# Keeping the rounded weights in device memory between chunks of a fused decoder layer

### What is the reference?

```python
h = _rmsnorm(x, norm1_g) * (1.0 + sc1) + sh1
b_gate, c_gate, xa, q, k, v, ga, gb = jnp.split(h @ w_in, cuts, axis=-1)
uc, new_conv = _causal_conv(c_gate * xa, conv_buf, conv_w)          # width 3
ya = (b_gate * uc) @ w_conv_out
o, k_state, v_state = attend(q, k, v, attn_sinks.reshape(N_KV_HEADS, GROUP))   # window 128
yb = o @ w_attn_out
mixed = jax.nn.sigmoid(ga) * ya + jax.nn.sigmoid(gb) * yb
x = x + g1 * (mixed @ w_mix_out)

h2 = _rmsnorm(x, norm2_g) * (1.0 + sc2) + sh2
a, val = jnp.split(h2 @ w_up, 2, axis=-1)
ac, new_ffn = _causal_conv(a, ffn_buf, ffn_conv_w)
x = x + g2 * ((jax.nn.gelu(ac, approximate=False) * val) @ w_down)
```

### What was edited?

Each piece of chunk 0, except those of w_ada, is written from the ring to an internal bf16 tensor in device memory after it has landed. The write of piece k-3 is issued ahead of load k, or earlier in that order if load k overwrites it, on the same POOL queue. Load k now also waits until the writes of the pieces that it overwrites have landed. The loads of chunks 1 and 2 read these bf16 tensors, without conversion, after a wait for the write of the same piece. The tiles, the ring, the order of the loads and all other engines' programs are unchanged.

```diff
+def kept_as(key):
+    return None if key[0] in ("adaT", "adaG") else (key[0],) + key[2:]
+
+COPIED = [k for k, key in enumerate(LOADS) if kept_as(key) and key[1] == 0]
+COPY_LANDED = {k: 16 * sum(len(pieces_of(i)) for i in COPIED if i % NW == k % NW and i <= k) for k in COPIED}
+COPY_AFTER = 3
...
+    kept = {kept_as(LOADS[k]): nc.dram_tensor("kept_" + "_".join(str(i) for i in kept_as(LOADS[k])), [128, size_of(LOADS[k])], BF16,
+                                              kind="Internal").ap() for k in COPIED}
...
             todo = list(range(len(UNITS)))
+            to_copy = list(COPIED)
+
+            def copy_back(k):
+
+                e.wait_ge(S["d_w%d" % (k % NW)], LANDED[k])
+                for a, b in pieces_of(k):
+                    e.dma_start(out=kept[kept_as(LOADS[k])][:, a:b], in_=ring[:, RING_AT[k] + a:RING_AT[k] + b]).then_inc(S["d_b%d" % (k % NW)], 16)
+
             for k, key in enumerate(LOADS):
...
                 for i in RING_OVER[k]:
                     name, cnt = table.get(("free", i), ("pe_ada", 1))
                     e.wait_ge(S[name], cnt)
-                src = source(key)
+                while to_copy and (to_copy[0] <= k - COPY_AFTER or to_copy[0] in RING_OVER[k]):
+                    copy_back(to_copy.pop(0))
+                for i in RING_OVER[k]:
+                    if i in COPY_LANDED:
+                        e.wait_ge(S["d_b%d" % (i % NW)], COPY_LANDED[i])
+                if kept_as(key) and key[1] > 0:
+                    first = KOF[(key[0], 0) + key[2:]]
+                    e.wait_ge(S["d_b%d" % (first % NW)], COPY_LANDED[first])
+                    src = kept[kept_as(key)]
+                else:
+                    src = source(key)
                 for a, b in pieces_of(k):
                     e.dma_start(out=ring[:, RING_AT[k] + a:RING_AT[k] + b], in_=src[:, a:b]).then_inc(S["d_w%d" % (k % NW)], 16)
```

More of the change, by code:

```diff
@@ L270 @@
 LANDED = [16 * sum(len(pieces_of(i)) for i in range(k % NW, k + 1, NW)) for k in range(len(LOADS))]
-SEMS = (["d_w%d" % i for i in range(NW)] + ["d_x%d" % i for i in range(6)] + ["d_y%d" % i for i in range(6)] +
+def kept_as(key):
[3 more added lines that the diff above has]
+COPY_AFTER = 3
+SEMS = (["d_w%d" % i for i in range(NW)] + ["d_b%d" % i for i in range(NW)] + ["d_x%d" % i for i in range(6)] + ["d_y%d" % i for i in range(6)] +
         ["d_t%d" % i for i in range(2)] + ["d_p%d" % i for i in range(3)] +
```

### Where does the old version spend its time?

The page is one execution under the profiler, slowest core; times in us unless marked ns, Lnnn a source line. Parts: engine busy times, 40 slices in busy tenths (PEclk is TensorE's granted clock), DMA queues, the critical chain, the costliest instruction groups (busy, mean ns, idle before and its releaser), DMA issues.

```text
span 1418.8 us, 25750 instructions; the slowest of 8 cores (1389.2 to 1418.8 us)
## 1 busy us (share of the span) xinstructions
PE 1195.0 (84%) x7896; PEld 650.0 (46%) x7896; DVE 675.3 (48%) x1373; ACT 600.2 (42%) x1573; POOL 351.3 (25%) x600
## 2 busy tenths in 40 slices
PE   0097788998899988989899799999956797959997
PEld 0054344554366533545455356644523453525543
DVE  0134344525666533645453666635623541647644
ACT  2234334531655631545552555560523443246622
POOL 1015344621011010345561011101334452001110
PEclk9998899999999999989999999999989798979999
DMA  9949999857599593698776667486999489648673
GB/s 184 158 100 135 123 118 142 125 108 123 97 169 159 93 188 70 138 183 166 139 123 103 113 129 116 88 167 108 170 117 160 85 113 106 114 89 139 112 131 107
DMA packets 137474, 181.14 MB, mean 128 GB/s; under 512 B 95424, under 2 KB 98496, under 8 KB 137152
## 3 DMA queue, kind: packets, MB, share of 16 engines
q0 software_dynamic: 38944, 126.59, 56.1%
q1 hardware_dynamic: 93120, 30.67, 17.6%
q10 hardware_dynamic: 5280, 22.25, 5.2%
HBM read 274.04 MB, written 13.89 MB: 203 GB/s over the span
## 4 chain that ended last, share of the span: by engine, by line
PE 65%; DMA 20%; ACT 4%; DVE 4%; issue 4%; POOL 2%; SPq 1%; DVEq 0%; ACTq 0%; POOLq 0%
PE ps L485 50%; PE ps L826 10%; DMA PT<-tmp 5%; DMA PT<-P 4%; DMA ring<-wcv_t 3%; DMA hT<-xn 3%; ACT xn L950 2%; DMA ring<-wdn_t 1%; DMA ring<-wq_t 1%; SPq L1601 1%; DMA x<-xin 1%; ACT sn L861 1%; DMA PnT<-Pn 1%; DVE smx L1277 1%; PE ps L545 1%
## 5 line engine op out<-in xcount | busy, mean ns | idle before, releaser
L485 PE MATMUL ps<-hT,ring 128*128 128x512 bf16 (+2 forms) x4512 | 749.5, 326 | 102.2 <-ACT hT L887 43.6
L485 PEld LDWEIGHTS ps<-hT,ring 128*128 128x128 bf16 x4512 | 414.3, 100 | 410.4 <-issue 151.8
L950 ACT ACTIVATE xn<-sn,smx,att_sb 128x193 bf16<-128x193 f32 (+1 forms) x272 | 145.1, 537 | 104.7 <-DVE smx L1280 104.5
L826 PE MATMUL ps<-ring,arena 128*128 128x512 bf16 x748 | 163.9, 382 | 6.1 <-DMA ring<-wdn_t 6.1
L1561 POOL TENSOR_SCALAR tmp<-xn,smx 128x192 bf16<-128x192 bf16 (+1 forms) x184 | 135.2, 745 | 31.0 <-DMA PT<-tmp 21.7
L485 PE MATMUL ps<-arena,ring 128*128 128x512 bf16 (+2 forms) x768 | 127.4, 318 | 1.8 <-DVE gp L1194 1.8
L826 PEld LDWEIGHTS ps<-ring,arena 128*128 128x128 bf16 x748 | 73.4, 98 | 95.4 <-issue 9.2
L1429 DVE SCALAR_TENSOR_TENSOR C_sb<-uext,vecB_sb,C_sb 128x512 f32<-128x512 bf16 (+1 forms) x110 | 70.8, 644 | 96.1 <-ACT C_sb L1054 95.8
L1579 POOL DMA_DIRECT2D ring<-wup_t x66 | 34.9, 529 | 327.7 <-PE ps L485 327.3
L1045 ACT ACTIVATE uext<-ps 128x512 bf16<-128x512 f32 (+1 forms) x110 | 56.4, 513 | 126.2 <-PE ps L485 126.2
L861 ACT ACTIVATE sn<-x 128x1024 bf16<-128x1024 f32 x40 | 42.0, 1050 | 146.8 <-DVE x L1205 133.6
(11 more groups left out here) (122 smaller groups left out, 983.8 us busy)
## 6 DMA issues: line engine op xcount, KB each, us to landing
ring<-wup_t POOLq DMA_DIRECT2D x66, 512.0 KB, 7.6
ring<-wcv_t POOLq DMA_DIRECT2D x24, 512.0 KB, 11.0
ring<-wg_t POOLq DMA_DIRECT2D x24, 512.0 KB, 7.4
ring<-wdn_t POOLq DMA_DIRECT2D x24, 512.0 KB, 6.8
ring<-wadaT_t POOLq DMA_DIRECT2D x16, 512.0 KB, 15.2
ring<-wq_t POOLq DMA_DIRECT2D x12, 512.0 KB, 10.7
ring<-wcv_t POOLq DMA_DIRECT2D x24, 256.0 KB, 13.9
ring<-wgb_t POOLq DMA_DIRECT2D x12, 512.0 KB, 5.8
```

Of the source, the lines that this page charges most:

```text
L485: ins = e.matmul(ps[:, b, 0:n], lhsT=lhs(kc), rhs=rhs(kc), start=(kc == 0), stop=(kc == 7))
L826: ins = e.matmul(ps[:, tt, 0:512], lhsT=AR[:, jf, tt * 128:(tt + 1) * 128], rhs=wv[:, jf - a, :], start=(jf == 0), stop=(jf == NJF - 1))
L950: ins = e.activation(out=ex[slot][:, i, 0:hi], in_=sn[slot][:, i, 0:hi], func=AF.Exp, scale=scale, bias=smx[:, slot, 3, i:i + 1], accum_ou ...
```

### How long did it take before?

| what | value |
|---|---|
| time, median of 3 runs | 1433.44 us (1423.53 to 1467.86) |
| the profiled execution, its own time | 1420.62 us |
| its span on the slowest core (core 1) | 1418.8 us |
| PE busy in the span | 1195.0 us (84%) |
| ACT, DVE, POOL busy | 42%, 48%, 25% |
| HBM read, written | 274.04 MB, 13.89 MB |
| DMA queue of the POOL loads (q0) | 126.59 MB, counted as bf16 |

### Faster or slower?

The edit cost 3.2% of the run time.

The changed kernel takes 1477.18 us (median of 4 runs, 1470.63 to 1542.06), the kernel before 1431.43 us in the same comparison. The ratio is 1.0323, with a 95% interval of 1.0251 to 1.0396: slower by 3.2%, about 46 us.

A forecast was written before the change was run, and what follows sets the result against it. TensorE was taken to bound the later part of each chunk, and transfers the attention part. 1433 us plus 28 us lost in chunk 0 minus 45 us gained in later chunks gave 1416 us, range 1372 to 1462 us.

The forecast's parts named there:

- Price in packet time: All chunks: 37.2 MB of writes add about 123 us of engine time; unconverted loads save about 223 us later.
- Later chunks, 45 us gained: Chunks 1 and 2: lighter loads recover half of 84 us TensorE idle time, 42 us, plus 3 us of load waits.
- Attention part of chunk 0, 20 us lost for 9.4 MB: Chunk 0 attention: 9.4 MB of writes (31 us) fall where engines are already full, costing 20 us.
- The rest of chunk 0, 27.8 MB hidden under a busy TensorE, 8 us lost: Later chunk 0: 27.8 MB of writes (92 us) mostly hide at DMA share 0.7 to 0.8; load waits cost 8 us.
- The waits on POOL: POOL's write waits starve chunk 0, 60 us lost; later chunks regain 15 us: 1478 us; slower by over 2%: chance 0.20.

### Why was the prediction wrong?

The prediction was 1416 us, range 1372 to 1462, with a gain in the later chunks of 45 us against a loss in chunk 0 of 28 us. The measured time, 1477.18 us, lies above the range. The gain came as forecast; the loss was three times as large. The main cause of the outcome: 37.2 MB of writes in chunk 0, which delay the weight loads and, once gate weights are written, the DMA transposes of attention weights, make its end 86 us later (544 to 630 us). With the writes kept and all waits for them removed the kernel was 95 us slower than before, with chunk 0 ending 79 us later; with the waits kept and an eighth of the bytes it was 29 us slower, with chunk 0 ending 18 us later. With all written and the float32 originals still loaded later, which is the cost without the gain, it was 109 us slower (90 to 128 us). Reading the copies gives back only about 45 to 51 us.

- *Price in packet time*: writes 3.3 us per MB, 123 us in all, and 223 us saved by unconverted loads. This was nearly right. With all written and the originals loaded, the POOL queue's packet time rose by 110 us (3.0 us per MB). In the changed kernel it fell from 906 to 687 us, 219 us, through the reads of the copies.
- *Later chunks, 45 us gained*, by half of TensorE's idle time of 84 us and 3 us of load waits: right in size, though why it should be half was a guess. In the matching stretches the idle time fell to 8 + 20 + 14 = 42 us. Chunk 1 went from 445 to 432 us and chunk 2 from 407 to 375 us. The gain is where the transposes of attention weights were slow: in chunk 2 from 988 us on they landed after a median 13.6 us (longest 33.5), after the change 5.1 us (longest 9.0). Of the 219 us of packet time saved, only this fifth was on the path.
- *Attention part of chunk 0, 20 us lost for 9.4 MB*: too small. With only these weights written the kernel was 35 us slower and the stretch to the mix 32 us longer, all of the 28 us of packet time and a little more. The reason given, engines already full, is not how it shows: in the changed kernel the DMA share of this stretch fell from 0.99 to 0.79, and the transposes of attention weights landed sooner than before, until gate weights were written (median over the eight cores 7.8 against 10.6 us). GpSimd stood about 79 us in this part for writes to land before it issued the next loads, and TensorE's waits for wcv rose from a median 12 to 36 us. TensorE lost clock too, 0.84 granted where 0.92 had been. Taking the waits out does not help, as the same bytes then slow the transfers themselves: the stretch was 42 us longer than before without waits and 50 us with them.
- *The rest of chunk 0, 27.8 MB hidden under a busy TensorE, 8 us lost*: this is the step that failed. With only these written the kernel was 64 us slower, and chunk 0 ended 60 us later. I took a DMA share of 0.7 to 0.8 as room for the writes. By the shares of the windows of the kernel before (0.70 from 235, 0.81 from 370 and 0.76 from 487 us) there was not even enough of it: (1 - 0.70) x 135 + (1 - 0.81) x 117 + (1 - 0.76) x 64 = 78 us of free engine time from 235 to 551 us against 83 to 92 us of writes (27.8 MB at 3.0 or 3.3 us). With only these pieces written, the last 9 transposes of attention weights of each core landed after a median 16.9 us, against 7.0 us before, and loads of wup after 13.8 us, against 10.2 us. On the core that was looked at closely two transposes, 20.6 and 24.0 us, were on the chain of waits, in a stretch where the chain of the kernel before had none. A likely second reason is the place of the writes: one is issued just ahead of a load, at the moment when a piece has been used up, so it stands before the load that TensorE needs next. That is argued and not shown, as no run issued the writes at another time, such as right after a piece has landed, or on another queue.
- *The waits on POOL*, the strongest way to the other side (60 us lost in chunk 0, 15 us gained, 1478 us): near the time, but by other amounts. The waits are real: POOL stood 6 to 10 us per wcv piece for a write to land, and while only attention weights are written it is they that grow, and not the times of the transfers. But they are long because of the bytes (with an eighth of the bytes chunk 0 ended 18 us later, not 88), and with all bytes and no waits it ended only 9 us earlier than with them. The loss was not 60 but 86 us and the gain not 15 but 45 to 51 us, so that 1478 us is near the measured time is luck.

The Trainium skill, on the page "DMA: Bandwidth & Descriptors" under "Issuing engines are not separate DMA queues", says that transfers started from different engines run on the same 16 DMA engines and interleave. The traces agree: the writes are issued by GpSimd, and the last 9 transposes of the SyncE queue in chunk 0 slowed down when only the weights behind the attention part were written, from a median 7.0 to 16.9 us over the eight cores. The same page, under "Two DMAs through the same engine are not ordered", says that only the completion semaphore gives the order of two transfers; that is why the changed kernel needs its waits at all. By that rule they could not be dropped to save the 9 us; the run without them writes from a constant tile instead.

What stays open: whether the writes hold up the others inside the DMA engines or at device memory, which all cores use at once; no run separates the two. Chunks 1 and 2 of the kernels that load the originals took 5 to 20 us longer than in the kernel before (857 to 872 against 852 us), though their work is the same; part of the 29 us of the run with an eighth of the bytes is there, and no run explains it.

### What carries over to other kernels?

A saving in the traffic of later passes is worth only the part of it that lies on their path, while the cost of making it is paid in the pass that is already the most loaded: here 219 us of packet time were saved for 45 to 51 us, and 110 us were spent for about 90 to 110 us. Before writes are called hidden under a busy TensorE, work out the free DMA time of that very stretch (here 78 us, for at least 83 us of writes), and look at who else stands in line there. A DMA share that falls is no sign that the traffic has stopped costing: here it fell from 0.99 to 0.79 in the stretch that lost most, as the issuing engine stood for writes to land. To tell the cost of bytes from that of waits, cut the bytes and keep the waits, then keep the bytes and cut the waits; and if both end alike, look at the times to landing, as one cost can take the place of the other.

### What did the runs show of the hardware?

- A load that is rounded from float32 to bf16 on its way cost 6.3 us of packet time per MB of bf16, over 16 engines. Writes of bf16 to device memory cost 3.0 us per MB, and the loads of the bf16 copies took (906 - 687) / 74.4 = 2.9 us per MB less than the rounded ones, so about half. A load of 512 KB of wup landed after a median 3.7 us instead of 6.6 to 7.5 us in the later chunks.
- The end of chunk 0 moved with the bytes of the writes, 562, 591 and 632 us for 4.7, 18.6 and 37.2 MB, about 2.1 us per MB (one execution each), although the kernel before had a DMA share of only 0.70 to 0.81 in the stretches that took most of them.
- DMA transposes of attention weights landed after a median 10.6 us (the first 15 of each core in chunk 0), and after 19.0 us when the same queue of loads also carried writes that nothing waited for. With GpSimd waiting for the writes they landed after 7.1 us.
- A write of an eighth of the bytes still takes its time to land: 3.5 us for 64 KB of wcv, against 6.4 us for 512 KB.
